# A hybrid encoder layer on one core: gate products of a recurrent block beside the next block's transposes, merged chunks turned behind every second unit

## The edit

The distance of two blocks becomes 10 units instead of 11, and the gate products of a block move from offset 3 to offset 10, which is the next block's offset 0: TensorE makes them there ahead of the next block's transposes. The transposes of odd blocks go to a second PSUM bank (that of `ps_c`), and the block's other steps move to later offsets. The merged chunks are turned behind units `N_O - 7`, `N_O - 5`, ..., `N_O + 7`. SyncE's program is not edited; it uses `RG_START`.

```diff
-RG_EVERY = 11
+RG_EVERY = 10
 RSUM_AT = [N_R + (q + 1) * 2 * (GU + RU) for q in range(CH // 2)]
 RG_START = [N_HEADS_END + 3 + RG_EVERY * n for n in range(BLOCKS)]
-assert RG_START[-1] + 10 <= N_R
+assert RG_START[-1] + RG_EVERY + 10 <= N_R + 5
+
+MT_AT = {N_O - RU + 1 + 2 * k: k for k in range(CH)}
...
-        rt = tq
+        rt = [bank.rearrange("p (a b) -> p a b", a=4) for bank in (bank4, ps_c[:])]
...  # ScalarE
-                if off == 2:
+                if off == 6:
                     act.wait_ge(xz_t, n + 1)
-                    act.activation(xc[:], rt[:, 0:2].rearrange("p a b -> p (a b)"), ACT.Identity,
+                    if n:
+                        act.wait_ge(hh_rdy, n)
+                    act.activation(xc[:], rt[n % 2][:, 0:2].rearrange("p a b -> p (a b)"), ACT.Identity,
...
-                if off == 5:
+                if off == RG_EVERY + 2:
                     act.wait_ge(rg_done, n + 1)
...
-                if off == 6:
+                if off == RG_EVERY + 3:
...
-                if off == 8:
+                if off == RG_EVERY + 5:
...
-                if off == 10:
+                if off == RG_EVERY + 7:
...
-                k = n - (N_O - RU) - 2
-                if 0 <= k < CH - 1:
-                    mt_round(k)
-                if n == N_O + 5:
-                    mt_round(CH - 1)
+                if n - 2 in MT_AT:
+                    mt_round(MT_AT[n - 2])
...  # VectorE: taps at 7 (was 2), then RG_EVERY + 2, + 3, + 5, + 8 (were 5, 6, 8, 10); mt_lo as mt_round
...  # TensorE
                 if off == 0:
-                    if n:
-                        pe.wait_ge(hh_rdy, n)
+                    if n >= 2:
+                        pe.wait_ge(hh_rdy, n - 1)
                     else:
                         pe.wait_ge(acc_free, FREED[FINAL["xr", 3]][1])
                     for s in range(2):
                         for t in range(NT):
-                            ins = pe.transpose(rt[:, s * 2 + t], store[:, (XR_BLK, ZR_BLK)[s] + n, t], ident[:])
+                            ins = pe.transpose(rt[n % 2][:, s * 2 + t], store[:, (XR_BLK, ZR_BLK)[s] + n, t], ident[:])
                     ins.then_inc(xz_t, 1)
-                if off == 3:
+                if off == RG_EVERY:
                     pe.wait_ge(xc_rdy, n + 1)
                     pe.wait_ge(wrg_in, n * 32 + 32)
...
-                if N_O - RU <= n < N_O - 1:
-                    mt_turn(n - (N_O - RU))
-                if n == N_O + 3:
-                    mt_turn(CH - 1)
+                if n in MT_AT:
+                    mt_turn(MT_AT[n])
```

More of the change, by code:

```diff
@@ L952, in rg_step @@
             def rg_step(off, n):
-                if off == 2:
+                if off == 7:
                     dve.wait_ge(tap0, n + 1)
@@ L957, in rg_step @@
                         st.did(dve.scalar_tensor_tensor(
-                            xc[:, back:], rt[:, 0:2].rearrange("p a b -> p (a b)")[:, :SEQ - back],
+                            xc[:, back:], rt[n % 2][:, 0:2].rearrange("p a b -> p (a b)")[:, :SEQ - back],
                             prm[:, tap:tap + 1], xc[:, back:], ALU.mult, ALU.add),
@@ L980, in rg_step @@
                     st.sync()
-                    st.did(dve.tensor_tensor(hh[:], rt[:, 2:4].rearrange("p a b -> p (a b)"), hh[:],
+                    st.did(dve.tensor_tensor(hh[:], rt[n % 2][:, 2:4].rearrange("p a b -> p (a b)"), hh[:],
                                              ALU.mult), hh_rdy, n + 1)
-                if off == 10:
+                if off == RG_EVERY + 8:
                     dve.wait_ge(yr_h, n + 1)
@@ L1065, in _ @@
                                           ).then_inc(rg_rdy, 1)
[L1066 to L1070, removed]
+                if n - 2 in MT_AT:
+                    mt_lo(MT_AT[n - 2])
             j, cc = len(JOBS) - 1, CH - 1
```

## The program it belongs to

```python
h    = rms(x) * norm_w * (1 + scale) + shift          # scale, shift, gate_res from c @ w_ada
q, k, v, z_a, f_logit, x_r, z_r = split(h @ w_in)
y_a  = (forgetting_attention(q, k, v, f_logit) * silu(z_a)) @ w_br_attn     # 16 heads of 128
xc   = causal_conv(x_r, 4 taps)                                             # 16 blocks of 128 channels
r, i = sigmoid(xc_block @ w_rg_a + b), sigmoid(xc_block @ w_rg_x + b)       # per block
a    = exp(-8 r softplus(-lambda));  hr = scan(a, sqrt(1 - a^2) * i * xc)
y_r  = (hr * silu(z_r)) @ w_br_rnn
g_a, g_r = split(sigmoid(h @ w_gate + b_gate))
merged = g_a * y_a + g_r * y_r
y    = x + gate_res * (merged @ w_out)
```

## The kernel as it stood

| | before |
|---|---|
| median of 3 runs | 2648.91 us |
| profiled execution | 2650.48 us |
| its span in the trace | 2648.7 us |
| TensorE busy | 2624.6 us (99%) |
| VectorE busy | 1889.8 us (71%) |
| ScalarE busy | 1232.8 us (47%) |
| chain that ended last | TensorE 98%, DMA 1%, VectorE 1% |
| granted clock of TensorE | 1.00 |

### One profiled run, no edit

The page is one execution under the profiler, slowest core; times in us unless marked ns, Lnnn a source line. Parts: engine busy times, 40 slices in busy tenths (PEclk is TensorE's granted clock), DMA queues, the critical chain, the costliest instruction groups (busy, mean ns, idle before and its releaser), DMA issues.

```text
span 2648.7 us, 31229 instructions
## 1 busy us (share of the span) xinstructions
PE 2624.6 (99%) x11842; PEld 2183.1 (82%) x11842; DVE 1889.8 (71%) x1872; ACT 1232.8 (47%) x1436; POOL 17.9 (1%) x32
## 2 busy tenths in 40 slices
PE   7999999999999999999999999999999999999999
PEld 7888888888888888888888888888888888888887
DVE  2679999898888566665666666668787878745454
ACT  3454333333333356554556666554444344433333
POOL 0000000000000000000000000000000000000000
PEclk9999999999999999999999999999999999999999
DMA  9599999999999566445666666679998999667675
GB/s 373 215 348 330 332 353 329 357 336 337 351 338 336 163 193 195 138 137 157 198 195 197 199 191 200 197 247 350 315 350 314 350 315 349 228 207 226 210 224 173
DMA packets 351129, 698.79 MB, mean 264 GB/s; under 512 B 26338, under 2 KB 30724, under 8 KB 350724
## 3 DMA queue, kind: packets, MB, share of 16 engines
q1 hardware_dynamic: 350608, 696.69, 78.2%
q10 hardware_dynamic: 372, 0.12, 0.0%
HBM read 692.45 MB, written 4.19 MB: 263 GB/s over the span
## 4 chain that ended last, share of the span: by engine, by line
PE 98%; DMA 1%; DVE 1%; ACT 0%; issue 0%; SPq 0%; DVEq 0%; ACTq 0%
PE ps_acc L1102 31%; PE ps_acc L1104 30%; PE ps_acc L1110 30%; PE ps_d L1131 1%; PE ps_c L1131 1%; PE ps_t L1184 1%; DMA ada_first<-in_w_ada 1%; PE ps_acc L1248 1%; PE ps_t L1229 1%; PE ps_c L1150 0%; DMA land<-in_w_gate 0%; PE ps_t L1182 0%; PE ps_t L1221 0%; PE ps_t L1173 0%; PE ps_t L1238 0%
## 5 line engine op out<-in xcount | busy, mean ns | idle before, releaser
L537 ACT ACTIVATE w_hi<-land 128x1024 fp32r<-128x1024 f32 x896 | 950.6, 1061 | 1288.9 <-PE ps_acc L1104 1048.6
L724 DVE TENSOR_TENSOR w_lo<-land,w_hi 128x1024 fp32r<-128x1024 f32 x896 | 1094.5, 1222 | 634.8 <-ACT w_hi L537 633.4
L1102 PE MATMUL ps_acc<-w_hi,h_hi 128*128 128x512 f32 x3068 | 1204.1, 392 | 0.3 <-ACT w_hi L537 0.3
L1104 PE MATMUL ps_acc<-w_hi,h_lo 128*128 128x512 f32 x3068 | 1195.5, 390 | 0.0
L1110 PE MATMUL ps_acc<-w_lo,h_hi 128*128 128x512 f32 x3068 | 821.9, 390 | 0.0
L1110 PEld LDWEIGHTS ps_acc<-w_lo,h_hi 128*128 128x128 f32 x3068 | 576.1, 188 | 121.9 <-DVE w_lo L724 1.3
L1102 PEld LDWEIGHTS ps_acc<-w_hi,h_hi 128*128 128x128 f32 x3068 | 576.7, 188 | 119.5 <-ACT w_hi L537 0.7
L1104 PEld LDWEIGHTS ps_acc<-w_hi,h_lo 128*128 128x128 f32 x3068 | 576.7, 188 | 119.0
L741 DVE SCALAR_TENSOR_TENSOR acc<-ada_ring,cvec,acc 128x1024 f32<-128x1024 f32 x217 | 277.9, 1281 | 6.5 <-DMA ada_ring<-in_w_ada 6.2
L1001 DVE SCALAR_TENSOR_TENSOR racc<-res_land,cvec,racc 128x1024 f32<-128x1024 f32 x124 | 158.6, 1279 | 0.8 <-DMA res_land<-in_w_ada 0.7
L854 DVE TENSOR_TENSOR store<-ps_acc,store 128x1024 f32<-128x1024 f32 x89 | 108.6, 1221 | 12.3 <-PE ps_acc L1110 12.0
(11 more groups left out here) (196 smaller groups left out, 1121.4 us busy)
## 6 DMA issues: line engine op xcount, KB each, us to landing
land<-in_w_in SPq DMA_DIRECT2D x384, 512.0 KB, 4.9
land<-in_w_gate SPq DMA_DIRECT2D x256, 512.0 KB, 4.6
ada_ring<-in_w_ada SPq DMA_DIRECT2D x224, 512.0 KB, 6.1
res_land<-in_w_ada SPq DMA_DIRECT2D x128, 512.0 KB, 7.6
land<-in_w_out SPq DMA_DIRECT2D x128, 512.0 KB, 4.4
land<-in_w_br_attn SPq DMA_DIRECT2D x64, 512.0 KB, 4.3
land<-in_w_br_rnn SPq DMA_DIRECT2D x64, 512.0 KB, 6.0
ada_first<-in_w_ada SPq DMA_DIRECT2D x32, 512.0 KB, 12.3
```

Of the source, the lines that this page charges most:

```text
L537: act.activation(w_hi[:, n % PARTS], land[:, n % LAND], ACT.Copy).then_inc(hi_rdy, 1)
L724: dve.tensor_tensor(w_lo[:, n % PARTS], land[:, n % LAND], w_hi[:, n % PARTS].bitcast(F32), ALU.subtract).then_inc(split_done, 1)
L1102: pe.matmul(ps_acc[:, par, t], l_hi(kk, t), w_hi[:, n % PARTS, kk], start=first and kk == 0, stop=False)
L1104: ins = pe.matmul(ps_acc[:, par, t], l_lo(kk, t), w_hi[:, n % PARTS, kk], start=False, stop=False)
```

## Forecast, written ahead of the run

The prediction took TensorE, busy 99% of the span, to set the time, with SyncE's loads deciding the change: 2648.9 + 40 (waits) - 2 (gains) = 2687 us, with 2676 to 2697 us for 8 in 10.

## Timing with the edit

The edit cost 2.7% of the run time.

The changed kernel takes 2721.07 us, median of 4 runs (2719.76 to 2726.23), against 2649.05 us before (4 runs, 2648.75 to 2649.7): a ratio of 1.0274, 95% interval 1.0261 to 1.0287, so 72 us slower. The profiled execution took 2720.8 us.

A forecast was written before the change was run, and what follows sets the result against it.

The forecast's parts named there:

- the stop of the queue outweighs the small gains: SyncE's queue, stopped at rg_done for the gate products, costs 40 us against some 2 us of gains; slower 0.92.
- It waits about 2.7 us in each of 15 blocks, 40 us: TensorE waits for late weights behind SyncE's stop: 5.8 us until they are rounded, against 3.15 us of TensorE work.
- 1.0 us reckoned: SyncE's two wrg issues after the gate products, 0.47 and 0.43 us with gaps, part of the 5.8 us.
- 3.7 us read from a stretch without a stop: Time from issue to landing for the weight load of unit RG_START[b]+2, part of the 5.8 us.
- The loads behind it catch up within two units: Weight loads queued behind SyncE's stop recover within two units, following the wait of about 2.7 us per block.
- 2 us of gains: Some 2 us saved in all: 0.6 us from the merged places, 1.5 us from turning the merged chunks.
- the chunks: Merged chunks turned behind every second unit remove waits for DVE's h_lo, the longest 0.99 us; 1.5 us gained.
- The merged place: Gate products and transposes in one place of TensorE's stream save 0.04 us for each of 15 places, 0.6 us.
- The rival, that transfers issued ahead cover the stop: At SyncE's stop no wait arises; small gains leave 2646.9 us; no separate chance given (faster 0.05, within 0.2% 0.03).
- over 11 us ahead: Before the change, SyncE issued block 1's wrg at 1279.35, over 11 us ahead of the unit it stands for.

## Looking back

### Why the direction was right and the size wrong

The main cause of the 72 us: SyncE's in-order queue waits in the iteration of unit `RG_START[b] + 1` for the last block's gate products, and the change moved those products from eight units earlier to that very place, so that the queue stops with all further weight loads behind it. With the `wrg` loads and their wait five units later, and all else as changed, the kernel took 2647.41 us instead of 2721.07 us, with no wait for `w_hi` left; with that stop alone added to the kernel before it took 2728.59 us.

- That the stop of the queue outweighs the small gains: right. SyncE's wait for the gate products is in the list of waits 15 times, 185.9 us in all, and TensorE's wait for `w_hi` rose from 0.3 to 50.6 us.
- "It waits about 2.7 us in each of 15 blocks, 40 us": this term failed, since it was put too small, and the sum had no term for what a wait costs behind its end. First the wait itself. The issues took 0.86 us against 1.0 us reckoned, but the load that leaves behind them landed after 4.22 us (block 1; 3.86 to 4.67 us in 14 blocks) instead of the 3.7 us read from a stretch without a stop; the idle time was 3.04 us there and 2.7 to 3.5 us in nearly all blocks. One block waited 6.60 us: its two loads of the gate bias went out ahead of the weights (lines below), which left 0.95 us later and landed after 6.83 us. Three blocks waited a second time (0.48, 0.48 and 1.27 us), and each of the 18 restarts cost about 0.28 us more than its idle time, leaving the clock aside. Together 50.6 + 18 x 0.28 = 55.6 us.
- Then the clock, which the sum of the prediction put at nothing, without a reason. Behind 11 of the 15 first waits TensorE ran some 3 us or more at half clock: matmuls of 512 columns start 0.43 us apart instead of 0.23 us. Of the 73.7 us between the spans with and without the stop, 55.6 us are waits and restarts, and the 18 us that remain agree with the 18.4 us that the granted clock of the 6 us behind each restart gives. With one weight load issued ahead of the gate matrices the first waits were about 1.8 us instead of 3.0, the mean clock was 0.998 instead of 0.992, and the kernel took 2698.88 us: behind the shorter waits less clock was lost. Which of the waits are followed by half clock stays open.
- The Trainium skill, "TensorE: Matmul & The Clock Gate", Part 1, says that the clock has a throttled level of 1.2 GHz, released to 2.4 GHz by activity, and that cold matmuls of 512 columns start 426.7 ns apart. The trace agrees on the level: 0.43 us apart at a granted clock of 0.51. That idle time costs a second time after it ends the trace shows behind 11 of the 15 first waits and not behind the other four.
- The loads behind it catch up within two units: right in 12 of 15 blocks, the three second waits above aside.
- "2 us of gains": borne out in size, though not clear of noise: without the stop the change is 2.3 us faster by medians, ratio 0.9991 (0.9982 to 1.0001). Nearly all is the chunks: turned behind every second unit in the kernel before they gave 2647.94 against 2649.7 us, 1.8 us, where 1.5 us were reckoned. The merged place gave less than reckoned: gate products, transposes and the unit behind them take 4.07 us without the stop (1286.72 to 1290.79), 1.35 us over an undisturbed unit of 2.72 us; in two places it was 0.91 us (1268.18 to 1271.81, 3.63 us) and 0.46 us, together 1.37 us, so 0.02 us for each place where 0.04 us stood.
- The rival, that transfers issued ahead cover the stop: did not happen. The landing buffers hold four units, the queue had stopped for up to 12.6 us when the products came, and the load of the second unit behind the place was late in every block.
- The lead that the `wrg` loads had before, "over 11 us ahead": the figure is right, its working is not. The ten units added to 1259.91 reach unit 410, at 1287 at least, only 7.7 us behind the issue at 1279.35; unit 411, in whose iteration SyncE issues them, began at 1291.21. No term of the sum rests on it.

The lines for the block with the bias loads, SyncE's timeline and then TensorE's in the changed kernel:

```profile
1619.79 0.43 SPq L486 DMA_DIRECT2D wrg<-in_w_rg_x  x1
1620.27 0.91 SPq L497 DMA_DIRECT2D gate<-in_b_gate  x2
1621.22 17.40 SPq L437 DMA_DIRECT2D land<-in_w_gate  x8
```

```profile
1629.18 0.79 PE L1100 MATMUL ps_acc<-w_hi,h_hi 128*128 128x512 f32 x1 [6.60 <-ACT w_hi L539]
```

### What to carry to other kernels

When a step is moved to a later place, look for every wait on its semaphore in the other engines' programs, the loader's above all: a queue that runs four units ahead stops all its loads at a wait that is satisfied only by the unit TensorE is working on, and two loads of 64 KB that nobody needs for nine units then delay the weights that are needed next. Put such a wait later, with time left for its loads to land; five units made 74 us here. And reckon an idle gap of a TensorE-bound kernel as more than its length: at 3 us it cost a restart of 0.28 us and, in 11 of 15 blocks, a stretch at half clock, together worth 18 us, 1.2 us for each of the 15.

### What the runs showed of the hardware

Merging two kinds of small float32 work in one place of TensorE's stream saved almost nothing: the four transposes add 0.46 us and the gate products 0.91 us in two places, and in one place 1.35 us together. The clock is not tied to the length of a single wait alone: behind 3.09 us (restart at 1593.73) it stayed at 1.00, while in the kernel with one load ahead of the gate matrices it fell behind 1.84 us (restart at 1609.66, 0.82 over 9.4 us). Nor does the kernel alone fix it: with the stop alone added to the kernel before, four launches of the same program ran at mean clocks of 0.987 to 0.991 and took 2732.32 to 2723.56 us, the longer the lower the clock. What decides it between 1.8 and 3.2 us stays open.
